# The sample's w_down tiles, loaded from GpSimd's queue

### What does this kernel compute?

```python
D_MODEL, D_FF = 1024, 2816
def swiglu(h, w_gate, w_up, w_down):
    return (jax.nn.silu(h @ w_gate) * (h @ w_up)) @ w_down
...
yp = yp + swiglu(rms_norm(yp, g_ffn[l]), w_gate[l], w_up[l], w_down[l])   # 1024 tokens
ys = ys + swiglu(rms_norm(ys, g_ffn[l]), w_gate[l], w_up[l], w_down[l])   # 32 tokens
y_prompt = rms_norm(yp, g_final)
y_sample = rms_norm(ys, g_final)
```

### What was edited?

The function `load_raw` moves from SyncE's program to GpSimd's, with the same waits. All 22 raw loads leave SyncE's order. In GpSimd's order tiles 0 to 12 stand after the last `act_sums`, and tiles 13 to 21 between `resid_even` and `resid_odd`.

```diff
-RAW_LOADS = {(1, 2): range(4, 6), (1, 5): range(6, 8), (2, 1): range(8, 10), (2, 3): range(10, 11),
-             (3, 5): range(11, 13), (4, 1): range(13, 15), (4, 3): range(15, 17), (5, 0): range(17, 19),
-             (5, 2): range(19, 21), (5, 4): range(21, 22)}
...
             store_piece(CHUNKS - 1, 3)
-            for r in range(2):
-                load_raw(r)
             store_step(CHUNKS - 1, 1)
...
-            for r in range(2, EARLY_SLOTS):
-                load_raw(r)
             store_sums(CHUNKS - 1)
...
-                    for r in RAW_LOADS.get((n, g), ()):
-                        load_raw(r)
                     load_w(GROUPS_A_FORM * n + g)
                     load_x(GROUPS_A_FORM * n + g)
...
             act_sums(CHUNKS - 1)
 
+            w_down = a["w_down"][0].rearrange("(f p) c -> p f c", p=P)
+
+            def load_raw(r):
+
+                h, c = divmod(r, CHUNKS)
+                slot = raw_slot(r)[0]
+                if r < EARLY_SLOTS:
+                    pool.wait_ge(product_done, product_count(STEPS - 1, P4))
+                elif r < CHUNKS:
+                    pool.wait_ge(raw_used, r - EARLY_SLOTS + 1)
+                else:
+                    pool.wait_ge(raw_used, max(CHUNKS, r - LATE_SLOTS + 1))
+                pool.dma_start(raw[slot], w_down[:, 2 * c:2 * c + 2, 512 * h:512 * h + 512]).then_inc(raw_landed[slot], 16)
+
...
+            for r in range(CHUNKS + LATE_SLOTS):
+                load_raw(r)
             for t in range(TILES):
                 resid_even(t)
+            for r in range(CHUNKS + LATE_SLOTS, 2 * CHUNKS):
+                load_raw(r)
             for t in range(TILES):
                 resid_odd(t)
```

More of the change, by code:

```diff
@@ L848, in load_x @@
                 sp.dma_start(dst, act_pairs[:, form, c0:c0 + pairs, :]).then_inc(xd_in_landed[k % STAGED_FORMS], 16)
[L850 to L860, removed]
             def load_resid(k):
```

### What did one profiled run look like?

One profiled execution on the slowest core, in us unless ns is written; L12 is line 12 of the kernel. 1 busy time (PEld: TensorE's weight loads), 2 busy tenths in 40 slices (PEclk: granted clock), 3 DMA queues, 4 the chain that ended last, 5 costly groups with the idle time before them and its releaser, 6 DMA issues.

```text
span 1026.6 us, 16280 instructions
## 1 busy us (share of the span) xinstructions
PE 1004.0 (98%) x5754; PEld 835.9 (81%) x5754; DVE 626.5 (61%) x877; ACT 389.2 (38%) x701; POOL 411.8 (40%) x444
## 2 busy tenths in 40 slices
PE   5999999999999999999999999999999999999997
PEld 4999998888887887787787787877878777877786
DVE  5475636766245786676766667666764737635725
ACT  6411145445232543333333333333333446324431
POOL 2011100000000467696696786876974400202045
PEclk9999999999999999999999999999999999999999
DMA  8311331100321444453643643644637999478814
GB/s 281 100 45 43 85 86 43 43 2 1 123 103 67 149 113 145 146 178 108 180 151 113 194 148 108 203 134 135 184 109 230 307 343 387 173 283 311 307 41 169
DMA packets 166274, 155.84 MB, mean 152 GB/s; under 512 B 16240, under 2 KB 129296, under 8 KB 166224
## 3 DMA queue, kind: packets, MB, share of 16 engines
q1 hardware_dynamic: 166224, 155.16, 47.0%
HBM read 114.17 MB, written 41.06 MB: 151 GB/s over the span
## 4 chain that ended last, share of the span: by engine, by line
PE 85%; DMA 6%; DVE 5%; SPq 1%; ACT 1%; issue 1%; POOL 0%; POOLq 0%; DVEq 0%; ACTq 0%
PE ps L1108 26%; PE ps L1110 25%; PE ps L1109 25%; DMA xd_in<-act_scratch 3%; PE ps L1394 2%; PE ps L1145 1%; DMA act_scratch<-act_sums 1%; PE ps L1280 1%; PE ps L1258 1%; DMA out_state_gmlp_v_sample<-work 1%; DVE x_dn L1905 1%; PE ps L1242 1%; DMA act_scratch<-ffn_blocks_even 1%; DVE work L1990 1%; PE ps L1482 1%
## 5 line engine op out<-in xcount | busy, mean ns | idle before, releaser
L1108 PE MATMUL ps<-x_forms,w_forms 128*128 128x512 f32 (+1 forms) x644 | 246.2, 382 | 0.7 <-DVE w_forms L1905 0.7
L1109 PE MATMUL ps<-x_forms,w_forms 128*128 128x512 f32 (+1 forms) x644 | 244.7, 380 | 0.0
L1110 PE MATMUL ps<-x_forms,w_forms 128*128 128x512 f32 (+1 forms) x644 | 244.5, 380 | 0.0
L1108 PEld LDWEIGHTS ps<-x_forms,w_forms 128*128 128x128 f32 x644 | 121.1, 188 | 28.2 <-issue 4.7
L1110 PEld LDWEIGHTS ps<-x_forms,w_forms 128*128 128x128 f32 x644 | 121.1, 188 | 23.0
L1109 PEld LDWEIGHTS ps<-x_forms,w_forms 128*128 128x128 f32 x644 | 121.1, 188 | 22.6
L1108 PE MATMUL ps<-w_dn,x_dn 128*128 128x512 f32 x308 | 121.6, 395 | 1.1 <-DVE y_acc_sample L2368 1.1
L1110 PE MATMUL ps<-w_dn,x_dn 128*128 128x512 f32 x308 | 119.9, 389 | 0.0
L1109 PE MATMUL ps<-w_dn,x_dn 128*128 128x512 f32 x308 | 119.9, 389 | 0.0
L955 POOL TENSOR_SCALAR meansq<-sumsq 128x1 f32<-128x1 f32 (+1 forms) x26 | 9.5, 365 | 246.3 <-ACT xn_ffn L1530 223.1
L1689 ACT CAST w_forms<-w_sums 128x512 fp32r<-128x512 f32 x88 | 54.6, 623 | 109.9 <-PE ps L1110 104.2
(11 more groups left out here) (254 smaller groups left out, 2113.0 us busy)
## 6 DMA issues: line engine op xcount, KB each, us to landing
xd_in<-act_scratch SPq DMA_DIRECT2D x35, 512.0 KB, 7.3
t_raw<-in_w_down SPq DMA_DIRECT2D x88, 128.0 KB, 2.6
act_scratch<-act_sums SPq DMA_DIRECT2D x22, 512.0 KB, 4.5
y_acc_odd<-in_w_down SPq DMA_DIRECT2D x22, 512.0 KB, 6.4
wd_in<-t_scratch SPq DMA_DIRECT2D x20, 512.0 KB, 7.0
wd_in<-in_w_down SPq DMA_DIRECT2D x15, 512.0 KB, 6.5
stage<-in_w_in SPq DMA_DIRECT2D x28, 256.0 KB, 3.5
w_stage_even<-in_w_gate SPq DMA_DIRECT2D x22, 256.0 KB, 3.3
```

The lines of the kernel that those rows point to most:

```text
L1108: mm(out, wh, xh, start=first, stop=False, skip_group_check=onto)
L1109: mm(out, wh, xl, start=False, stop=False, skip_group_check=onto)
L1110: return mm(out, wl, xh, start=False, stop=last, skip_group_check=onto)
```

### How long did it take before?

| what | before |
|---|---|
| median of 3 runs | 1028.12 us (1028.02 to 1028.37) |
| profiled execution: its time / its span | 1028.31 / 1026.6 us |
| TensorE (PE) busy over the span | 1004.0 us (98%) |
| GpSimd (POOL) busy over the span | 411.8 us (40%) |
| TensorE busy in 842 to 875 us | 31.86 of 33.00 us |
| DMA share / rate in 842 to 875 us | 1.05, 386 GB/s |
| DMA share / rate in 875 to 905 us | 0.47, 171 GB/s |
| SyncE issues raw tiles 0 and 1 | 800.58 us |
| raw tiles used after group (3, 0): start | 898.23 us |
| last matmul starts | 1019.80 us |

### Did it help?

Slower: a run takes 1.9% more time than it did.

| what | after |
|---|---|
| median of 4 runs | 1048.17 us (1048.04 to 1048.93) |
| before, 4 runs | 1028.17 us |
| time after over time before | 1.0187, 95% interval 1.0174 to 1.0201 |
| profiled execution: its time / its span | 1048.09 / 1046.3 us |
| TensorE busy over the span | 1010.4 us (97%) |

What follows compares the result with a forecast made beforehand. The prediction took TensorE to bound the kernel in the down-projection, idle only 1.1 us there. It summed 1028.1 + 4.5 (first place, net) + 8.5 (second place) = 1041 us, range 1033 to 1050.

Steps and rivals of the forecast that it cites:

- a lower clock: After TensorE idles, it may come back at a lower clock for a short time; held by the range's upper end.
- The first wait: At raw tiles 0 and 1, loaded after the last act_sums addition: TensorE waits some 5.5 us, net +4.5.
- the later gain: In the down-projection, TensorE's 1.1 us idle before one group waiting for the sample's additions, forecast to vanish.
- The second wait: At tiles 13 and 14, issued after all four resid_even and landing at about 918.5 to 919.5: TensorE waits some 8.5 us.
- Tiles 15 to 21: Late raw tiles of the down-projection: issued as their slots empty, about as before; no time added.
- The gain side: In the down-projection, the most that earlier raw tiles can give back: about 1.1 us of TensorE idle time.
- strongest way to the other side: Loads land in 2 to 3 us, freed SyncE brings residuals early, neither wait opens; only 1.1 us won, 1027.0.
- A queue of GpSimd's that delivers late by itself: Follow-up rival, any raw load on GpSimd's queue: late wherever it stands in the order; 1029.5 or more with six moved.
- A freed SyncE that crowds the tiles out: Follow-up rival at tiles 13 and 14: SyncE without raw loads fills the transfer engines, delaying tiles; 1040 or more.

### Why was the prediction right in its mechanism and short in its size?

**The main cause.** The change, which moved all raw loads from SyncE's program to GpSimd's, made the kernel 20.0 us slower (1.0187 of before, interval 1.0174 to 1.0201), because GpSimd executes its program in order and two groups of loads were put behind arithmetic that was not ready or not finished: tiles 0 and 1 behind the last act_sums additions, tiles 13 and up behind four residual additions that themselves wait for a load of SyncE's. With all loads left on GpSimd's queue and only six of them (0, 1 and 13 to 16) moved ahead of that arithmetic, the kernel took 1027.38 us, 0.9984 of before, with no wait of TensorE in the down-projection. The page "PSUM — Partial Sum Buffer" of the Trainium skill says, under "Engine vs sequencer instructions", that GpSimd's queue is strictly first in, first out; the trace agrees: the load of tile 13 was issued at 921.30, although its slot had been empty since about 905.3, when TensorE had finished with tile 11.

**The two places.** The prediction named two waits of TensorE, at tiles 0 and 1 and at tiles 13 and 14, and forecast 13 us slower, 1041; both waits came, and the 1048.17 measured lie in its range of 1033 to 1050. The range had its room above for a lower clock, but by the traces the clock took only some 2.4 us of the 20 (an estimate: the four matmuls of a tile that comes alone take 1.85 us at 0.50 and 0.98 at 1.00, which happened twice, and 0.6 came after the first place). Most of the missing 7 us are in the two waits themselves. With tiles 0 and 1 alone moved ahead the kernel took 1042.02 us, 6.2 less than the changed kernel; with tiles 13 and 14 alone, 1036.52, 11.65 less.

**The first wait was mis-sized.** The wait at tiles 0 and 1 was put at 5.5 us, with 4.5 left after the later gain (by its own times, 821 less 815.94, it is 5.1). It cost 7.3, with 5.9 left: 4.3 of waiting for tile 0, then 2.4 because tile 1 came 1.5 us after tile 0 and the eight small matmuls ran at the granted clock of 0.50, and 0.6 until the clock was back at 1.00. Both tiles had been forecast for about 821; tile 0 was there then, tile 1 only at 822.4. What the slower clock adds was left to the range.

**The second wait was mis-sized most.** The wait at tiles 13 and 14 was put at 8.5 us and cost 13.2. The chain was the one forecast (residual loads, residual additions, then the tiles), and each link ran a little longer. The residual loads were issued at 910.03, where the forecast's 903 plus the shift of 6.6 us that TensorE had by then gives 909.6. The additions began at 915.42 and ended at 921.36, 5.9 us instead of 5.6, since one of them took 2.25 us. Tile 13 landed 5.9 us after its issue, tile 14 2.0 us after tile 13; the forecast had allowed 5 and 1. Then the small matmuls ran at the granted clock of 0.50. Together, 10.4 us of waiting and 2.9 in the small matmuls.

**Tiles 15 to 21.** That they would be issued as their slots empty, about as before, held in the changed kernel only because TensorE was late itself. Once tiles 13 and 14 came in time, tiles 15 and 16 were late behind the same additions: 0.4 and 1.8 us of waiting with tiles 13 and 14 alone moved ahead, 1.2 and 1.6 with tiles 0 and 1 moved ahead as well.

**The gain side.** The forecast took 1.1 us as the most there was to win, the one idle time of TensorE before the change. Without that wait, the stretch that held it is 1.4 us shorter: from the group with tile 10 to the group with tiles 11 and 12 it takes 39.29 us instead of 40.73, in the changed kernel and in the kernel with six loads moved ahead alike. The latter took 1.6 us less than before by its ratio (interval 0.5 to 2.8), and no idle time is left in it. The forecast's strongest way to the other side, both waits closed and only that 1.1 us won, 1027.0, is close to this kernel's time, but by other places in the order and not by transfers of 2 to 3 us, as it had supposed: a tile took 7.2 us to land there (median).

**Rivals that fell.** A queue of GpSimd's that delivers late by itself would have left waits in the kernel with the six loads moved ahead; there are none. The page "DMA: Bandwidth & Descriptors" of the Trainium skill says, under "Issuing engines are not separate DMA queues", that transfers started by SyncE, ScalarE or GpSimd end on the same 16 DMA engines and that issuing from several saves only issue time. The traces do not contradict it: the median of a raw tile from issue to landing was 6.4 us from SyncE before, 6.5 from GpSimd in the changed kernel, and 6.6 to 7.2 in the four kernels with loads moved; which engines carried a transfer no run here shows. A freed SyncE that crowds the tiles out fell too, since it is freed in the kernel of 1027.38 us as well.

**What stays open.** Another 0.6 us of the changed kernel's time had come up before its first wait, in a part that the change does not touch. In the profiled executions without that wait, the kernel before among them, the same sample group starts anywhere from 815.53 to 817.34 us, so 0.6 is within that spread; what causes the spread is not shown. The split of the lost time between waiting and clock is read from the traces, and was not tried by itself.

### What carries over to other kernels?

A load that is moved to another engine's queue takes on that engine's order: before moving it, list what stands ahead of it there and when each of those instructions can end, waits of their own included. Where the wait for the slot is the only true dependence, put the load ahead of arithmetic that waits for something else, at the point of the order where its slot comes empty. And check the next loads in line too: curing the first late pair here made the pair behind it late.

### What did the runs show that was not expected?

- A TensorE idle for 4.25 us came back at a granted clock of 0.50. In the profiled execution of the kernel with tiles 0, 1, 13 and 14 moved ahead, even two waits of 1.2 and 1.6 us were followed by some 6 us near that level, with 0.43 us from matmul to matmul instead of 0.23. But two waits of 0.4 and 1.8 us at the same tiles, in the kernel with tiles 13 and 14 alone moved ahead, left the clock at 1.00. So a short wait can cost more than its length, and need not. The windows show it (length, busy us and instructions of PE, PEld, DVE, ACT and POOL, PEclk, DMA share, GB/s), two of the first kernel, then two of the second:

```profile
924.00:927.00 3.00, 2.53 (x6) 0.77 (x7) 0.00 (x0) 0.00 (x0) 0.14 (x1) 0.50 0.53 193
927.00:931.00 4.00, 4.00 (x12) 3.15 (x11) 0.00 (x0) 1.61 (x3) 0.59 (x1) 0.55 0.41 131
...
932.00:933.00 1.00, 1.00 (x5) 0.21 (x2) 0.00 (x0) 0.00 (x0) 0.00 (x0) 1.00 0.83 287
933.00:934.00 1.00, 1.00 (x5) 0.82 (x5) 0.00 (x0) 0.20 (x1) 0.67 (x1) 1.00 0.46 184
```

- GpSimd issued three raw loads back to back (813.45, 2.40 us for the three) and the fourth only after a pause of 5.2 us, at 821.07, when TensorE had begun on the first tile (820.89). Such pauses, 2.3 to 4.7 us, stand in the four kernels with loads moved too, each ahead of the fourth of four loads that follow one another closely. They cost nothing here, as the fourth tile was wanted 12 us later. What sets the number of three was not tried.
- Additions on GpSimd and operations of VectorE took turns. In the changed kernel a VectorE operation that takes 1.22 us undisturbed began at 918.00, inside a GpSimd addition that ended at 919.16, and ended at 920.24; the next addition, begun at 919.11, ended 1.12 us after that (2.25 us instead of 1.27). The page "GPSIMD Engine Reference" of the Trainium skill says, under "Key points", that GpSimd shares its SBUF interfaces with VectorE and contends with VectorE instructions that have two SBUF inputs; the trace agrees, since VectorE's operation here reads two tiles, wd_in and w_dn. The turns need not be even: in the kernel of 1027.38 us one such VectorE operation took 6.57 us and ended 1.09 us after the last of four GpSimd additions, which took 1.28 to 1.30 us each. It cost nothing there, as TensorE did not wait; what decides whose turn it is was not tried.

```profile
911.61 6.57 DVE L1905 TENSOR_TENSOR x_dn<-xd_in,x_dn 128x1024 fp32r<-128x1024 f32 x1
...
912.08 1.30 POOL L1062 TENSOR_TENSOR y_acc_even<-resid,down_u 128x512 f32<-128x512 f32 x1
913.32 1.29 POOL L1064 TENSOR_TENSOR y_acc_even<-y_acc_even,resid 128x512 f32<-128x512 f32 x1
914.57 1.28 POOL L1062 TENSOR_TENSOR y_acc_even<-resid,down_u 128x512 f32<-128x512 f32 x1
915.81 1.28 POOL L1064 TENSOR_TENSOR y_acc_even<-y_acc_even,resid 128x512 f32<-128x512 f32 x1
```
